# A transformer layer with routed experts: the ring of split weight chunks, the register loads and the first weight transfer

**Profile.** The page is one execution under the profiler, slowest core; times in us unless marked ns, Lnnn a source line. Parts: engine busy times, 40 slices in busy tenths (PEclk is TensorE's granted clock), DMA queues, the critical chain, the costliest instruction groups (busy, mean ns, idle before and its releaser), DMA issues. The chain is left out here.

```text
span 2556.2 us, 29367 instructions
## 1 busy us (share of the span) xinstructions
PE 1995.9 (78%) x10260; PEld 1598.1 (63%) x10260; DVE 1473.2 (58%) x2085; ACT 898.5 (35%) x1395; POOL 333.4 (13%) x398
## 2 busy tenths in 40 slices
PE   5896889588788424878679999998970988898990
PEld 1785767477644323878358888886760777777770
DVE  1445556588734458775342444445443878788775
ACT  4322133366511231212031211112210767777760
POOL 0000031100000032544000122222002000000002
PEclk9998889799999555878889999998985999999895
DMA  6312263212010053212113323332105566599728
GB/s 233 91 34 26 48 220 125 57 38 56 1 35 15 9 141 74 68 33 58 52 50 93 86 81 93 99 117 84 66 35 212 191 209 237 189 357 333 294 94 323
DMA packets 219307, 297.71 MB, mean 116 GB/s; under 512 B 70429, under 2 KB 138925, under 8 KB 217150
## 3 DMA queue, kind: packets, MB, share of 16 engines
q1 hardware_dynamic: 185122, 222.81, 26.6%
q0 software_dynamic: 16464, 50.55, 6.9%
q10 hardware_dynamic: 17616, 22.94, 2.5%
HBM read 227.49 MB, written 62.00 MB: 113 GB/s over the span
## 5 line engine op out<-in xcount | busy, mean ns | idle before, releaser
L1643 PE MATMUL ps<-me_h_high,me_w_high 128*128 128x512 f32 x512 | 199.7, 390 | 0.0
L1644 PE MATMUL ps<-h_low,me_w_high 128*128 128x512 f32 x512 | 199.5, 390 | 0.0
L1645 PE MATMUL ps<-me_h_high,me_w_low 128*128 128x512 f32 x512 | 199.2, 389 | 0.0
L2201 PE MATMUL ps<-ex_w_high,ex_x_high 128*128 128x512 f32 x384 | 162.5, 423 | 6.3 <-DVE ex_x_low L2334 5.9
L1682 ACT ACTIVATE me_gs<-ps 128x1024 f32<-128x1024 f32 x32 | 32.9, 1027 | 359.1 <-PE ps L1645 359.1
L2203 PE MATMUL ps<-ex_w_high,ex_x_low 128*128 128x512 f32 x384 | 157.6, 411 | 0.0
L2202 PE MATMUL ps<-ex_w_low,ex_x_high 128*128 128x512 f32 x384 | 157.6, 410 | 0.0
L2328 DVE TENSOR_TENSOR ex_w_low<-ex_Wg,ex_w_high 128x1024 fp32r<-128x1024 f32 x96 | 115.0, 1222 | 71.7 <-ACT ex_w_high L2265 69.3
L2265 ACT ACTIVATE ex_w_high<-ex_Wg 128x1024 fp32r x96 | 99.1, 1055 | 130.1 <-DMA ex_Wg<-moe_w_gate 71.1
L2328 DVE TENSOR_TENSOR ex_w_low<-ex_Wu,ex_w_high 128x1024 fp32r<-128x1024 f32 x96 | 113.2, 1219 | 38.9 <-ACT ex_w_high L2265 37.6
L1725 DVE TENSOR_TENSOR region<-me_gs,ps 128x1024 f32<-128x1024 f32 x24 | 29.3, 1220 | 172.0 <-ACT me_gs L1682 172.0
(11 more groups left out here) (454 smaller groups left out, 4736.7 us busy)
## 6 DMA issues: line engine op xcount, KB each, us to landing
ex_Wg<-moe_w_gate SPq DMA_DIRECT2D x16, 2048.0 KB
ex_Wu<-moe_w_up SPq DMA_DIRECT2D x16, 2048.0 KB
ex_Wd<-moe_w_down SPq DMA_DIRECT2D x16, 2048.0 KB, 9.7
xs<-region SPq DMA_DIRECT2D x16, 1024.0 KB, 9.5
me_w_raw<-w_in SPq DMA_DIRECT2D x32, 512.0 KB, 4.7
ys<-ex_yo ACTq DMA_DIRECT2D x25, 512.0 KB, 7.0
ex_xt<-xs SPq DMA_DIRECT2D x24, 512.0 KB, 8.6
region<-w_mod POOLq DMA_DIRECT2D x43, 256.0 KB, 3.2
```

What stands on the lines that cost most here:

```text
L1643: pe.matmul(g.ps[:, s + j, :], wh, h_high[:, k, cols], start=(k == 0), stop=False)
L1644: pe.matmul(g.ps[:, s + j, :], wh, h_low[:, k, cols], start=False, stop=False)
L1645: i = pe.matmul(g.ps[:, s + j, :], wl, h_high[:, k, cols], start=False, stop=(k == KD - 1))
L2201: pe.matmul(out, x_high[s][:, k, :], wh, start=(k == 0), stop=False)
```

**Timings so far.**

| what | value |
|---|---|
| time, median of three (lowest, highest) | 2554.81 us (2548.59, 2564.48) |
| the profiled execution: its time, its span | 2558.32 us, 2556.2 us |
| busy: TensorE, VectorE, ScalarE, GpSimd | 1995.9, 1473.2, 898.5, 333.4 us |
| split, high part (ScalarE), mean of one, gate / up / down weights | 1055 / 1062 / 1062 ns |
| split, low part (VectorE), mean of one, gate / up / down weights | 1222 / 1219 / 1219 ns |
| matmul 128x512 of gate and up weights, mean of one, high.high | 423 ns |
| store of one output block `ys<-ex_yo`, from issue to landing (median) | 7.0 us |
| load of one block of tokens `ex_xt<-xs` (median) | 8.6 us |

**Reference program.**

```python
scores = sigmoid(h @ w_router)          # 16 experts, the best 2 of one group for each of 1024 tokens
def expert_block(args):                 # a block: 128 rows of one expert, padded with empty rows
    xb, e = args
    return (silu(xb @ w_g[e]) * (xb @ w_u[e])) @ w_d[e]
y = map(expert_block, (xs, block_expert)) * row_weight[:, None]
f = zeros.at[row_token].add(y)
x = x + g2 * f                          # D = 1024, FF = 512, all float32
```

**Patch.** The ring has six chunks instead of four, and four chunks of a pair (not three) are split before its tokens. Of the table, ScalarE and VectorE load the entries of a pair's first block at its start and those of the second block inside the pair. The first block's copy out of PSUM goes from ScalarE to VectorE, and its store to the start of the next pair. Routing gets its raw weight buffers at a fixed place, and SyncE asks for the three weight matrices of block 0 as soon as the table says which expert it is; block 0 is then marked as not fresh. The stores of zeros have a semaphore of their own, and all output blocks lie one place later in `ys`.

```diff
--- before.py
+++ after.py
@@ -1970,6 +1970,8 @@
     run = sb("run", [P, 2, 2, 32])
     dst = sb("dst", [P, 2, NL])
     ws = sb("ws", [P, 3, NL])
+    g.ex_raw = nc.alloc_sbuf_tensor_at("ex_W", [P, 2, 3 * KD * FF], F32, offset=g.z_at).ap()
+    first = g.ex_raw[:, 0, :]
     e, link = g.ro, g.link
     block = ctx.enter_context(nc.Block())
     NEGB = 1e30
@@ -1979,6 +1981,11 @@
         sp.dma_start(rb[:, :], g.router_bias.partition_broadcast(P)).then_inc(e.loaded, 16)
         sp.dma_start(blk[:, :], g.k_blk).then_inc(e.loaded, 16)
         sp.dma_start(tri[:, 0, :], g.k_cum[0]).then_inc(e.loaded, 16)
+        sp.wait_ge(e.table_done, 1)
+        ex = sp.value_load(g.bexpi[0:1, EXPERT, 0:1], min_val=0, max_val=NEXP - 1)
+        for w, (v, n_, loaded) in enumerate(((g.moe_w_gate, FF, g.ex.g_loaded), (g.moe_w_up, FF, g.ex.u_loaded), (g.moe_w_down, D, g.ex.d_loaded))):
+            src = v.rearrange("e (k p) f -> e p k f", p=P)[bass.ds(ex, 1)].rearrange("o p k f -> (o p) k f")
+            sp.dma_start(first[:, w * KD * FF:(w + 1) * KD * FF].rearrange("p (k f) -> p k f", f=n_), src).then_inc(loaded, 16)
 
     @block.gpsimd
     def _(pool):
@@ -2072,6 +2079,7 @@
         link(dve.memset(fresh[:, 0:1], 1.0))
         link(tt(fresh[:, 1:], bexp[:, 0:31], bexp[:, 1:], ALU.is_lt))
         link(dve.tensor_copy(g.bexpi[:, FRESH, :], fresh[0:1, :]))
+        dve.memset(g.bexpi[:, FRESH, 0:1], 0).then_inc(e.table_done, 1)
 
         link(dve.tensor_copy(run[:, 0, 0, :], fresh[:, :]))
         link(ts(run[:, 0, 1, :], fresh[:, :], -2.0, 1.0, ALU.mult, ALU.add))
@@ -2094,7 +2102,7 @@
             link(tt(tE[:, :, :], oh[:, k], pos[:, :, :], ALU.mult))
             link(tr(dst[:, k, :], tE[:, :, :], AX.X, ALU.add))
         dve.tensor_copy(g.dsti[:, :], dst[:, :, :].rearrange("p k t -> p (k t)")).then_inc(e.dst_done, 1)
-        dve.tensor_scalar(g.srci[:, :], dst[:, :, :].rearrange("p k t -> p (k t)"), float(P), None, ALU.add)
+        dve.tensor_scalar(g.srci[:, :], dst[:, :, :].rearrange("p k t -> p (k t)"), float(2 * P), None, ALU.add)
 
 
 def g_mult128(g, dve, link, blk):
@@ -2107,10 +2115,12 @@
 
     sb = lambda n, s, d=F32: ctx.enter_context(nc.sbuf_tensor("ex_" + n, s, d))
     two = lambda n, s, d=F32: [sb(f"{n}{j}", s, d) for j in range(2)]
-    RING = 4
-    CHUNKS = 12
+    RING = 6
     CH = D
-    raw = [sb(n, [P, 2, KD * FF]) for n in ("Wg", "Wu", "Wd")]
+    assert nc.sbuf_base == g.z_at
+    WN = KD * FF
+    sb("W_place", [P, 2, 3 * WN])
+    raw = g.ex_raw
     w_high, w_low = sb("w_high", [P, RING, CH], F32R), sb("w_low", [P, RING, CH], F32R)
     xt = [nc.alloc_sbuf_tensor_at(f"ex_xt{j}", [P, D], F32, offset=g.modb_at + 4 * D * j).ap() for j in range(2)]
     zt = nc.alloc_sbuf_tensor_at("ex_zt", [P, D], F32, offset=g.modb_at + 8 * D).ap()
@@ -2145,14 +2155,14 @@
 
     def raw_chunk(q, slot):
         s, w, c = CHUNK[q]
-        return raw[w][:, bass.ds(slot[s], 1), c * CH:(c + 1) * CH].rearrange("p o f -> p (o f)")
+        return raw[:, bass.ds(slot[s], 1), w * WN + c * CH:w * WN + (c + 1) * CH].rearrange("p o f -> p (o f)")
 
     @block.sync
     def _(sp):
         n = pairs(sp)
         one3 = lambda v, i: v[bass.ds(i, 1)].rearrange("o p a -> (o p) a")
         one4 = lambda v, i: v[bass.ds(i, 1)].rearrange("o p k f -> (o p) k f")
-        slot_of = lambda W, w, n: W[:, bass.ds(w, 1), :].rearrange("p o (k f) -> p (o k) f", f=n)
+        slot_of = lambda W, w, n: raw[:, bass.ds(w, 1), W * WN:(W + 1) * WN].rearrange("p o (k f) -> p (o k) f", f=n)
         for loaded in (e.g_loaded, e.u_loaded, e.d_loaded):
             sp.sem_inc(loaded, 16)
         with sp.Fori(0, N2) as j:
@@ -2167,7 +2177,7 @@
                         ex = entry(sp, EXPERT, i, 0, NEXP - 1)
                         w = entry(sp, SLOT, i, 0, 1)
                         sets = entry(sp, SETS16, i, 16, 16 * NEXP)
-                        for W, v, loaded, free, n_ in ((raw[0], wgv, e.g_loaded, 8 * s + 4, FF), (raw[1], wuv, e.u_loaded, 8 * s + 8, FF), (raw[2], wdv, e.d_loaded, 4 * s + 20, D)):
+                        for W, v, loaded, free, n_ in ((0, wgv, e.g_loaded, 8 * s + 4, FF), (1, wuv, e.u_loaded, 8 * s + 8, FF), (2, wdv, e.d_loaded, 4 * s + 20, D)):
                             sp.wait_ge(e.w_used, PAIR * j + free)
                             sp.wait_ge(loaded, sets)
                             sp.sem_inc(e.part_asked, 1)
@@ -2241,9 +2251,8 @@
     @block.scalar
     def _(act):
         n = pairs(act)
-        act.wait_ge(e.zero_made, 1)
-        for s in range(2):
-            act.sem_inc(e.y_free[s], 16)
+        act.wait_ge(e.zero_made, 2)
+        act.sem_inc(e.y_free[1], 16)
         act.sem_inc(e.y_kept[0], 1)
 
         def y_copy(s):
@@ -2254,8 +2263,8 @@
 
         with act.Fori(0, N2) as j:
             with act.If(j < n):
-                sets = [entry(act, SETS16, 2 * j + s, 16, 16 * NEXP) for s in range(2)]
-                slot = [entry(act, SLOT, 2 * j + s, 0, 1) for s in range(2)]
+                sets = [entry(act, SETS16, 2 * j, 16, 16 * NEXP)]
+                slot = [entry(act, SLOT, 2 * j, 0, 1)]
 
                 def high(q):
                     s, w, c = CHUNK[q]
@@ -2277,18 +2286,23 @@
                     act.wait_ge(e.h_turned[s], j + 1)
                     act.activation(flat(h_high[s]), g.ps[:, 6, :], ACT.Copy).then_inc(e.h_high_done[s], 1)
 
-                for q in range(3):
+                act.sem_inc(e.zero_stored, 32)
+                high(0)
+                for q in range(1, 4):
                     high(q)
                 act.wait_ge(e.w_used, PAIR * j + PAIR)
                 act.wait_ge(e.y_free[1], 16 * j + 16)
                 y_copy(1)
                 x_copy(0)
-                high(3)
+                x_copy(1)
+                act.wait_ge(e.y_kept[0], j + 1)
+                y_store(0, 2 * j)
                 act.wait_ge(e.y_kept[1], j + 1)
-                y_store(1, 2 * j)
-                x_copy(1)
+                y_store(1, 2 * j + 1)
                 for q in range(4, 8):
                     high(q)
+                sets.append(entry(act, SETS16, 2 * j + 1, 16, 16 * NEXP))
+                slot.append(entry(act, SLOT, 2 * j + 1, 0, 1))
                 gate(0)
                 for q in range(8, 16):
                     high(q)
@@ -2299,29 +2313,29 @@
                 h_copy(1)
                 high(22)
                 high(23)
-                used(act, 19, j)
-                act.wait_ge(e.y_free[0], 16 * j + 16)
-                y_copy(0)
-                act.wait_ge(e.y_kept[0], j + 2)
-                y_store(0, 2 * j + 1)
             with act.Else():
                 for s in range(2):
-                    act.dma_start(ys[bass.ds(2 * j + s + 1, 1)].rearrange("o p a -> (o p) a"), zt[:, :]).then_inc(e.y_free[s], 16)
+                    act.dma_start(ys[bass.ds(2 * j + s + 2, 1)].rearrange("o p a -> (o p) a"), zt[:, :]).then_inc(e.zero_stored, 16)
         act.wait_ge(e.w_used, PAIR * n + PAIR)
-        act.wait_ge(e.y_free[1], 16 * (N2 + 1))
+        act.wait_ge(e.y_free[1], 16 * n + 16)
         y_copy(1)
+        act.wait_ge(e.y_kept[0], n + 1)
+        y_store(0, 2 * n)
         act.wait_ge(e.y_kept[1], n + 1)
-        y_store(1, 2 * n)
-        act.wait_ge(e.y_free[0], 16 * (N2 + 1))
-        act.wait_ge(e.y_free[1], 16 * (N2 + 2))
+        y_store(1, 2 * n + 1)
+        act.wait_ge(e.y_free[0], 16 * n + 16)
+        act.wait_ge(e.y_free[1], 16 * n + 32)
+        act.activation(yo[0][0:1, 0:1], yo[0][0:1, 0:1], ACT.Copy)
+        act.wait_ge(e.zero_stored, 32 * N2)
 
     @block.vector
     def _(dve):
         n = pairs(dve)
+        dve.memset(yo[0][:, :], 0.0).then_inc(e.zero_made, 1)
         dve.memset(zt, 0.0).then_inc(e.zero_made, 1)
         with dve.Fori(0, N2) as j:
             with dve.If(j < n):
-                slot = [entry(dve, SLOT, 2 * j + s, 0, 1) for s in range(2)]
+                slot = [entry(dve, SLOT, 2 * j, 0, 1)]
 
                 def low(q):
                     dve.wait_ge(e.w_high_done, PAIR * j + q + 1)
@@ -2345,13 +2359,15 @@
                     dve.wait_ge(e.h_high_done[s], j + 1)
                     dve.tensor_tensor(flat(h_low[s]), g.ps[:, 6, :], flat(h_high[s]).bitcast(F32), ALU.subtract).then_inc(e.h_split[s], 1)
 
-                for q in range(3):
+                low(0)
+                for q in range(1, 4):
                     low(q)
                 x_rest(0)
-                low(3)
-                low(4)
                 x_rest(1)
-                for q in range(5, 11):
+                for q in range(4, 8):
+                    low(q)
+                slot.append(entry(dve, SLOT, 2 * j + 1, 0, 1))
+                for q in range(8, 11):
                     low(q)
                 multiply(0)
                 for q in range(11, 16):
@@ -2365,6 +2381,9 @@
                 h_rest(1)
                 low(22)
                 low(23)
+                used(dve, 19, j)
```

(10 more changed lines are left out.)

**Estimate beforehand.** TensorE was taken to bound inside pairs, VectorE to set the remaining gap. Gains of 15 us over eleven boundaries, 7 for early weights and 5 at the end sum to 27 us: 2528 us, range 2507 to 2547.

**After the run.** New time over old: 0.9759, so faster.

| | before | after |
|---|---|---|
| time, median (lowest, highest) | 2555.85 us (2548.59, 2564.48) | 2493.93 us (2492.31, 2496.56) |
| the profiled execution: its time, its span | 2558.32, 2556.2 us | 2492.31, 2490.5 us |

The medians are of four executions each; the 2554.81 us ahead of the prediction was the median of three of them. The ratio is 0.9759, 95% interval 0.9735 to 0.9784: 62 us faster, where 27 had been forecast.

The account below looks back on a forecast made before the run.

Parts of the forecast that it names:

- What bounds the part: Twelve pairs of blocks: TensorE bounds inside a pair, six matmuls 1.36 us; what remains of the gap is set by VectorE.
- The chain on VectorE: Between pairs, VectorE's work from the split of h to the first matmul: 11.7 us, against 12.0 before.
- The term of 2.1 us: Loop and one register load on VectorE between output copy and next splits: about 2.1 us, estimated from ScalarE's 3.9.
- The ring: Two more ring slots: VectorE's chain starts about 1.1 us sooner a pair, as the multiply no longer queues behind splits.
- Weights asked for during routing: Ahead of the first pair: the 10.9 us wait goes, but 6 MB share DMA with 8 MB of scatter; net 7 us.
- case for a slower kernel: Weights stretch the scatter 20 us against 11 won, VectorE's copy adds 13 us over the boundaries: 2577 us; chance slower 0.07.
- The end: After the last expert matmul: output copied without waiting for stores of zeros, one landing in about 7 us; 5 us gained.

**Why the forecast went the right way and was too small.**

The kernel became 62 us faster (2555.9 to 2493.9 us); 27 us were forecast, and 2493.9 lies below the range of 2507 to 2547. The main cause is that the engines no longer stop between two pairs of blocks. ScalarE used to end a pair with an output copy, a wait for that copy and a store, and only then went through the loop and four register loads, 3.9 us with nothing under way; TensorE stood idle, and its clock fell behind the gap. With copy and store put back on ScalarE in the changed kernel, the ring of six kept, the time was 2540.1 us: 46 of the 62 us are lost. With the ring put back to four alone it was 2518.4 us. The two overlap, and are not to be added. Copy and store were put back together: that the wait ahead of the store opens the hole is read from the timelines, where the hole follows the store's issue, and no run shows it by itself.

Point by point:

- **What bounds the part.** Right: TensorE inside a pair, idle between pairs. The eleven gaps between pairs fell from 72.1 to 41.2 us, and in what is left of one VectorE works without a break, as forecast.
- **The chain on VectorE: the step that failed.** From VectorE's split of h to a pair's first matmul the forecast laid splits, output copy, "loop and a load about 2.1", splits and token split end to end: 11.7 us, against 12.0 before. The term of 2.1 us was 0. VectorE went from the output copy (2090.43 + 1.21 us) straight into the next pair's splits (2091.56), and the chain took 9.3 us (to 2097.51). Over eleven boundaries the term made the forecast some 23 us too small. The 3.9 us on ScalarE, from which it had been scaled, were real: with copy and store back on ScalarE and two loads instead of four the same stretch took 2.74 us, so about 0.6 us a load. But there ScalarE has no work queued, since it waited for its own copy before the store. With all loads back at the pair's start, and nothing else changed, the changed kernel took 2495.0 us, about its own 2493.9: VectorE still had no hole, and ScalarE one of 1.23 us that nobody waited for. That agrees with the Trainium skill, "Advanced Engine Details and Errata", section "Sequencer Loop", which says that engine instructions go into a queue while the sequencer reads on.
- **The clock: left out.** Before, about 93 matmuls at the heads of the pairs started 0.43 us after the one before instead of 0.23, with the granted clock in the expert part at 0.94; after, one did, at 1.00. That is 92 fewer at 0.20 us each, about 18 us, and the forecast had no term for it although the slow matmuls stood in the timeline right behind the row that it read. With 24 useless transposes in each gap, the kernel before took 2535.1 us, 20 us less, with gaps as long as ever: so the idle gap causes it. The Trainium skill, "TensorE: Matmul & The Clock Gate", section "Wait — 56ns, not 53.3ns?", gives 426.7 and 215.7 ns between starts of back-to-back matmuls of 512 columns at 1.2 and 2.4 GHz. The trace agrees at the lower level with 0.43 us; at the upper one it has 0.227 us, which is what counts here.
- **The ring.** The forecast counted 1.1 us a pair for it, for the multiply that no longer queues behind splits. The kernel before with six chunks took 2544.3 us, 11 us less: right in size and mechanism, since the multiply no longer stood behind a split and the stall for the low part of h (8.1 us in sum) vanished. In the changed kernel it is worth 24.5 us: with four chunks the gap grew from 3.7 to 4.4 us, that stall came back, and the clock fell again in some pairs.
- **Weights asked for during routing, 7 us.** Missed: 0 or a little less. The wait for the output copy ahead of the first pair did fall, from 10.9 to 3.3 us, but the draining of the scattered rows grew from 27.5 to 37.1 us. Without the early transfer the changed kernel took 2490.0 us, not slower. The forecast named this contention and took it for less than it was. Its case for a slower kernel took it for more, 20 us against 9.6, and added VectorE's copy in full at each boundary: that copy does lie in the chain, with 1.21 us, but the chain still became 2.7 us shorter.
- **The end, 5 us.** Right in size by the two traces: from the last expert matmul to the first gather 9.7 us instead of 15.1. The forecast's reason used the wrong price, about 7 us for a store of zeros to land; that is the median of an output block, and one of zeros had 4.2. Before, six of them were also issued one behind the other, and the output copy began 9.4 us after the last matmul; after, 1.8. No run isolated it.

With these measured in place of the forecast's terms, an estimate gives 27 + 23 for the term of 2.1 us + 18 for the clock - 9 for the weights (7 forecast, 2.3 lost by the traces) = 59 us, against the 62 measured.

Four chunks split ahead of the tokens instead of three was not tried alone, nor was the copy apart from its store.

**What to carry to other kernels.**

Look for an engine that waits for its own last result at the end of a loop turn: what its sequencer has to do then, the branch and the register loads, was in the open here, while the same loads behind queued work cost the kernel no time. Moving copy and store away was worth 46 us here and spreading the register loads nothing measurable, so look at such a store first. When an idle gap of TensorE is shortened, count also the matmuls behind it: read how far apart they start, and add the excess to the sum.

**What the runs showed of the hardware.**

- What stood before the slow matmuls. A gap here runs from the start of a pair's last matmul to that of the next pair's first; in it TensorE only transposes the two blocks' tokens. No gap of 3.7 to 3.8 us was followed by matmuls 0.43 us apart (33 gaps, in the changed kernel, with all loads at the pair's start and without the early weights). Gaps of 4.4 us were in five of eleven cases (ring of four), gaps of 5.8 us and more in all 33 (the kernel before, the same with a ring of six, and the changed kernel with copy and store on ScalarE). Of eleven gaps of 6.0 to 6.8 us with 24 more transposes in them, none was.
- A transfer of 6 MB laid over a scatter of 8 MB lengthened the scatter's draining by 9.6 us (27.5 to 37.1 us). While the scatter drained alone (1937 to 1963 us) 323 GB/s were moved, with the transfer beside it (1937 to 1974 us) 358 GB/s. Over the same stretch of 39 us in both kernels, before and then after, it was 286 and 350 GB/s; in the one before the scatter is over at 1964:

```profile
1936.00:1975.00 39.00, 1.97 (x8) 1.57 (x8) 1.16 (x3) 0.00 (x0) 15.50 (x16) 0.50 0.74 286
```

```profile
1936.00:1975.00 39.00, 0.00 (x0) 0.00 (x0) 1.76 (x6) 0.00 (x0) 15.47 (x16) 0.50 0.88 350
```
